# Order of the expert loads, and gate and up weights in blocks of their own, in the MoE loop of a hybrid backbone layer

### What does this kernel compute?

```python
h_lat = modulate(rmsnorm(x, norm2_g[l]), sh2, sc2).reshape(-1, D_MODEL)
f = hier_moe(h_lat, moe_w_group[l], ..., moe_w_gate[l], moe_w_up[l], moe_w_down[l])
x = x + gt2 * f.reshape(x.shape)
return rmsnorm(x, final_norm_g)

def hier_moe(h, w_group, b_group, w_expert, b_expert, w_gate, w_up, w_down):
    ...                                  # weights: top-1 group, top-2 experts in it
    for gi in range(MOE_GROUPS):
        sl = slice(gi * MOE_PER_GROUP, (gi + 1) * MOE_PER_GROUP)
        a = jnp.einsum('td,edf->tef', h, w_gate[sl])
        u = jnp.einsum('td,edf->tef', h, w_up[sl])
        act = jax.nn.silu(a) * u * weights[:, gi, :, None]
        out = out + jnp.einsum('tef,efd->td', act, w_down[sl])
```

### Which lines change?

Three things change in the loads of the experts. Gate and up get a block each for every buffer, instead of interleaved columns. Row p*8+t of a matrix now lies on partition p as its t-th piece, so that one partition's part of gate or up is 8 KB in a row both in DRAM and on the chip. And SyncE issues, after gate and up of tile j+2, the down weights of tile j+1 instead of those of j+2. The new order of rows has to hold for the activations too: VectorE writes the normed rows with their columns reordered, the router's weights are loaded in that order, and scale and shift pass through DRAM once to be reordered.

```diff
-        expert_slots = cut(ring, 0, 2, KT, 2 * HID)
+        expert_slots = cut(ring, 0, 2, 2, KT, HID)
...
-            load(wr[:, :, 0:4], moe_w_group[0].rearrange("(t p) n -> p t n", p=P), "in_router")
+            load(wr[:, :, 0:4], moe_w_group[0].rearrange("(p t) n -> p t n", t=KT), "in_router")
...
+            sp.wait_ge(s["dve_ada"], 17)
+            with nc.allow_non_contiguous_dma(reason="two vectors, put into another order"):
+                for n, v in enumerate((scale2, shift2)):
+                    sp.dma_start(mod_dram[n].rearrange("(t p) -> p t", p=P), v).then_inc(s["stored"], 16)
+            sp.wait_ge(s["stored"], 32)
+            for n, v in enumerate((scale2_row, shift2_row)):
+                load(v, mod_dram[n].rearrange("(p t) -> p t", t=KT), "in_vec")
...
-            def load_gate_up(j, m):
-                e = sp.value_load(expert_of[0:1, bass.ds(j, 1)], min_val=0, max_val=EXPERTS - 1)
+            def load_gate_up(e, m):
                 for n, w in enumerate((moe_w_gate, moe_w_up)):
-                    sp.dma_start(expert_slots[:, m, :, n * HID:n * HID + HID],
-                                 w[0, bass.ds(e, 1)].rearrange("e (t p) f -> p (e t) f", p=P)).then_inc(in_expert[m], 16)
-                return e
+                    sp.dma_start(expert_slots[:, m, n, :, :],
+                                 w[0, bass.ds(e, 1)].rearrange("e (p t) f -> p (e t) f", t=KT)).then_inc(in_expert[m], 16)
...
             for m in range(2):
                 sp.sem_inc(y_stored[m], 16)
-                load_down(load_gate_up(m, m), m)
+                e = expert(m)
+                load_gate_up(e, m)
+                if m == 0:
+                    load_down(e, m)
             pairs = sp.value_load(pair_count, min_val=8, max_val=16)
 
             with sp.Fori(0, pairs - 1) as i:
                 for m in range(2):
+                    e_next, e_down = expert(i * 2 + (m + 2)), expert(i * 2 + (m + 1))
                     sp.wait_ge(s["pe_au"], i * 2 + m + 1 + FREE)
-                    e = load_gate_up(i * 2 + m + 2, m)
-                    sp.wait_ge(s["pe_down"], i * 4 + 2 * m + 2 + FREE)
-                    load_down(e, m)
+                    load_gate_up(e_next, m)
+                    sp.wait_ge(s["pe_down"], i * 4 + (2 * m + FREE))
+                    load_down(e_down, 1 - m)
+            e_down = expert(pairs * 2 - 1)
+            sp.wait_ge(s["pe_down"], pairs * 4 + (FREE - 4))
+            load_down(e_down, 1)
...
-                dve.tensor_scalar(x1n[:, i, :], x1[:, i, :], rstd[:, i:i + 1], None, ALU.mult).then_inc(s["dve_x1n"], 1)
+                dve.tensor_scalar(x1n[:, i, :].rearrange("p (t q) -> p q t", t=KT), x1[:, i, :].rearrange("p (q t) -> p q t", t=KT),
+                                  rstd[:, i:i + 1], None, ALU.mult).then_inc(s["dve_x1n"], 1)
...
-                    last = mm(bank(m), slot_hT[:, m, k, :], expert_slots[:, m, k, :], k == 0, k == KT - 1)
+                    last = mm(bank(m), slot_hT[:, m, k, :], expert_slots[:, m, :, k, :], k == 0, k == KT - 1)
```

More of the change, by code:

```diff
@@ L131, in hybrid_flow_backbone @@
         shift1 = cut(small, 16, 2, KT)
+        scale2_row = cut(small, 248, KT)
+        shift2_row = cut(pk, 0, KT)
         scale2 = cut(small, 32, KT)
@@ L281, in hybrid_flow_backbone @@
         parts = cut(arena, 0, 4, 2, D)
+        mod_dram = nc.dram_tensor("second_mod", [2, D], F32, kind="Internal").ap()
         rows_dram = nc.dram_tensor("normed_rows", [T, D], F32, kind="Internal").ap()
@@ L433, in _ @@
             load(final_gain, final_norm_g.rearrange("(a d) -> a d", a=1).to_broadcast([P, D]), "in_res")
-            load(wr[:, :, 0:4], moe_w_group[0].rearrange("(t p) n -> p t n", p=P), "in_router")
-            load(wr[:, :, 4:20], moe_w_expert[0].rearrange("(t p) n -> p t n", p=P), "in_router")
+            load(wr[:, :, 0:4], moe_w_group[0].rearrange("(p t) n -> p t n", t=KT), "in_router")
+            load(wr[:, :, 4:20], moe_w_expert[0].rearrange("(p t) n -> p t n", t=KT), "in_router")
             load(wr_bias[:, 0:4], moe_b_group[0:1, :].to_broadcast([P, 4]), "in_router")
             load(wr_bias[:, 4:20], moe_b_expert[0:1, :].to_broadcast([P, 16]), "in_router")
+            sp.wait_ge(s["dve_ada"], 17)
[5 more added lines that the diff above has]
+                load(v, mod_dram[n].rearrange("(p t) -> p t", t=KT), "in_vec")
             w_out_k = w_out[0].rearrange("(t p) n -> p t n", p=P)
@@ L469, in _, with expert @@
                 sp.dma_start(rows_dram[i * P:i * P + P, :], x1n[:, i, :]).then_inc(rows_stored, 16)
-            def load_gate_up(j, m):
-                e = sp.value_load(expert_of[0:1, bass.ds(j, 1)], min_val=0, max_val=EXPERTS - 1)
+            def expert(j):
+                return sp.value_load(expert_of[0:1, bass.ds(j, 1)], min_val=0, max_val=EXPERTS - 1)
+            def load_gate_up(e, m):
                 for n, w in enumerate((moe_w_gate, moe_w_up)):
-                    sp.dma_start(expert_slots[:, m, :, n * HID:n * HID + HID],
-                                 w[0, bass.ds(e, 1)].rearrange("e (t p) f -> p (e t) f", p=P)).then_inc(in_expert[m], 16)
-                return e
+                    sp.dma_start(expert_slots[:, m, n, :, :],
+                                 w[0, bass.ds(e, 1)].rearrange("e (p t) f -> p (e t) f", t=KT)).then_inc(in_expert[m], 16)
             def load_down(e, m):
@@ L501, in _ @@
                 sp.dma_start(out[0, i * P:i * P + P, :], x1[:, i, :]).then_inc(s["stored"], 16)
-            sp.wait_ge(s["stored"], 16 * TT)
+            sp.wait_ge(s["stored"], 32 + 16 * TT)
         @block.gpsimd
@@ L797, in second_rows @@
                     act.activation(h2T[:, i % 2, kt, :], bank(4 + kt // 4, (kt % 4) * P, (kt % 4) * P + P), ACT.Identity,
-                                   bias=shift2[:, kt:kt + 1], scale=scale2[:, kt:kt + 1]).then_inc(s["act_hT2"], 1)
-            act.wait_ge(s["dve_ada"], 17)
+                                   bias=shift2_row[:, kt:kt + 1], scale=scale2_row[:, kt:kt + 1]).then_inc(s["act_hT2"], 1)
+            act.wait_ge(s["in_vec"], 16 * 13)
             sums = Steps(act, s["act_ssq2"])
@@ L823, in modulate @@
                     act.activation(slot_hT[:, m, kt, :], bank(2, kt * P, kt * P + P), ACT.Identity,
-                                   bias=shift2[:, kt:kt + 1], scale=scale2[:, kt:kt + 1]).then_inc(s["act_h"], 1)
+                                   bias=shift2_row[:, kt:kt + 1], scale=scale2_row[:, kt:kt + 1]).then_inc(s["act_h"], 1)
             def half_silu(j, m):
@@ L1265, in _ @@
             dve.wait_ge(s["in_x1"], 16)
+            dve.wait_ge(s["in_vec"], 16 * 13)
             def second_norm(i):
@@ L1405, in modulate @@
                 for kt in range(4, KT):
-                    dve.tensor_scalar(slot_hT[:, m, kt, :], bank(3, (kt - 4) * P, (kt - 3) * P), scale2[:, kt:kt + 1],
-                                      shift2[:, kt:kt + 1], ALU.mult, ALU.add).then_inc(s["dve_h"], 1)
+                    dve.tensor_scalar(slot_hT[:, m, kt, :], bank(3, (kt - 4) * P, (kt - 3) * P), scale2_row[:, kt:kt + 1],
+                                      shift2_row[:, kt:kt + 1], ALU.mult, ALU.add).then_inc(s["dve_h"], 1)
             def multiply(j, m):
```

### What did one profiled run look like?

One profiled execution on the slowest core, in us unless ns is written; L12 is line 12 of the kernel. 1 busy time (PEld: TensorE's weight loads), 2 busy tenths in 40 slices (PEclk: granted clock), 3 DMA queues, 4 the chain that ended last, 5 costly groups with the idle time before them and its releaser, 6 DMA issues. The chain is left out here.

```text
span 2057.6 us, 20376 instructions
## 1 busy us (share of the span) xinstructions
PE 1825.9 (89%) x7107; PEld 1173.8 (57%) x7107; DVE 831.7 (40%) x1533; ACT 371.7 (18%) x747; POOL 156.0 (8%) x235
## 2 busy tenths in 40 slices
PE   5789999998899999999999999999999668888880
PEld 1344456445566665978777777777785434434440
DVE  5771343434444432167644434344223422222226
ACT  0422100102322320035300101010004211111112
POOL 3500000000000010034200000000000010000003
PEclk9999999999999999889999999999999788999895
DMA  4350232462000000210121111121261087888776
GB/s 159 148 204 0 82 138 89 151 220 102 1 1 0 0 1 17 65 42 0 44 52 41 51 41 51 31 51 41 74 235 60 22 293 262 302 294 294 261 241 255
DMA packets 142629, 227.22 MB, mean 110 GB/s; under 512 B 10167, under 2 KB 105872, under 8 KB 140401
## 3 DMA queue, kind: packets, MB, share of 16 engines
q1 hardware_dynamic: 133361, 192.96, 28.4%
q0 software_dynamic: 5760, 20.97, 2.9%
q10 hardware_dynamic: 3456, 12.58, 1.5%
HBM read 205.54 MB, written 29.36 MB: 114 GB/s over the span
## 5 line engine op out<-in xcount | busy, mean ns | idle before, releaser
L1468 PE MATMUL psum<-arena 128*128 (+8 forms) x1752 | 318.5, 339 | 32.1 <-DVE arena L1384 8.5
L1468 PEld LDWEIGHTS psum<-arena 128*128 128x128 f32 (+2 forms) x1752 | 243.2, 189 | 103.4 <-issue 67.2
L1468 PE MATMUL psum<-ring,branches 128*128 128x512 f32 x512 | 250.3, 648 | 46.8 <-DMA ring<-in_moe_w_up_dram 43.7
L1468 PE MATMUL psum<-normed_parts,ring_parts 128*128 128x512 f32 x512 | 226.0, 441 | 0.1
L1468 PEld LDWEIGHTS psum<-ring,branches 128*128 128x128 f32 x512 | 104.6, 209 | 175.8 <-issue 173.3
L1468 PE MATMUL psum<-normed_parts,arena_parts 128*128 128x512 f32 x512 | 200.3, 391 | 0.0
L1468 PE MATMUL psum<-ring_parts 128*128 128x512 f32 x512 | 199.5, 390 | 0.0
L1468 PE MATMUL psum<-normed,ring 128*128 128x512 f32 (+1 forms) x416 | 174.2, 581 | 5.4 <-ACT branches L744 2.2
L1468 PEld LDWEIGHTS psum<-normed,ring 128*128 128x128 f32 x416 | 79.4, 191 | 99.5 <-issue 92.0
L1468 PE MATMUL psum<-arena,ring 128*128 128x256 f32 (+1 forms) x384 | 118.2, 470 | 13.4 <-DVE arena L943 6.1
L1468 PE MATMUL psum<-branches,arena 128*128 128x512 f32 x256 | 120.1, 591 | 0.0
(11 more groups left out here) (273 smaller groups left out, 1912.3 us busy)
## 6 DMA issues: line engine op xcount, KB each, us to landing
ring<-in_ada_w_dram SPq DMA_DIRECT2D x12, 2048.0 KB, 9.9
ring<-in_moe_w_gate_dram SPq DMA_DIRECT2D x24, 1024.0 KB, 9.9
ring<-in_moe_w_up_dram SPq DMA_DIRECT2D x24, 1024.0 KB, 12.3
arena<-in_moe_w_down_dram SPq DMA_DIRECT2D x24, 1024.0 KB, 8.4
ring<-in_w_in_dram SPq DMA_DIRECT2D x32, 512.0 KB, 3.9
expert_rows<-branches ACTq DMA_DIRECT2D x24, 512.0 KB, 6.9
ring<-in_forward_basis_dram SPq DMA_DIRECT2D x4, 2048.0 KB, 7.3
ring<-in_inverse_basis_dram SPq DMA_DIRECT2D x4, 2048.0 KB, 7.3
```

The lines of the kernel that those rows point to most:

```text
L1468: return pe.matmul(dst, lhsT, rhs, start=first, stop=last)
```

### How fast was the old version?

| | before |
|---|---|
| Median of 3 runs | 2067.07 us (2065.03 to 2071.69) |
| Profiled execution, its own time | 2059.41 us |
| Profiled execution, span | 2057.6 us |
| PE busy | 1825.9 us, 89% |
| Gate load, 1024 KB, median issue to landing (x24) | 9.9 us |
| Up load, 1024 KB (x24) | 12.3 us |
| Down load, 1024 KB (x24) | 8.4 us |
| Forward basis load, 2048 KB (x4) | 7.3 us |
| PE matmul 128x512, ring,branches (x512) | mean 648 ns |
| PE matmul 128x256, ring,normed (x320) | mean 430 ns |

### What did the forecast say?

The prediction took late up-weight loads, with TensorE and DMA nearly in balance, to bound the expert loop. From 2067 us it took 65 us of waits and low clock and added 3 us: 2005 us, range 1994 to 2026 us.

### Did it help?

Run time went down by 3.6%.

The changed kernel took 1991.46 us (median of 4 runs, 1988.46 to 1997.81), the kernel before 2067.16 us (2065.03 to 2071.69). The ratio is 0.9635, with a 95% interval of 0.9606 to 0.9664: 75.7 us less.

A forecast was written before the change was run, and what follows sets the result against it.

The forecast's parts named there:

- TensorE's own pace: Expert loop: a tile without a wait takes 11.5 us on TensorE, against 14.6 us each over 21 tiles.
- low clock and waits be gone: Expert loop: nearly all 43.7 us of up-weight waits should go, and the low clock that makes 16 matmuls take 8.82 us.
- 65 us of gain: Third to 24th tile: 21 x (14.6 - 11.5), about 65 us above TensorE's own pace, to be saved.
- 3 us more for short waits that stay and for the cost of the new writes: Added costs: 2 us for a few remaining waits, 1 us for the DRAM round trip and VectorE's reordered writes.
- The base of the sum: The 2067 us of the kernel before, from which the forecast subtracted 65 us and to which it added 3 us.
- The DMA engines are 83.7% busy ... 11.8 us for each tile, above TensorE's 11.5: Expert loads before: busy share over 240 us read as 11.8 us of DMA per tile, so long runs must quicken them.
- The count of 17 tiles: Expert loads before: 17 tiles taken as loaded in the 240 us window, giving 11.8 us of DMA each.
- The estimate of 10 to 10.5 us: Expert loads after: with long runs, DMA takes 10 to 10.5 us for each tile, below TensorE's pace.
- Gate and up do go out earlier: Expert loop: next tile's gate and up issue some 4.5 us earlier, with some 16 us between issue and need.
- The way to the other side: Gate and up matmuls: two-piece operand costs two 430 ns passes, 161 us more, 2166 us; slower was given 0.03.

### Why was the prediction wrong by a little, and its account by more?

**The main cause.** The kernel became 75.7 us faster (2067.16 to 1991.46 us) because of the order in which the loads are issued. The new order alone, with the old short runs, took 1990.92 us. The old order put a down load of 1 MB ahead of gate and up in the queue, and issued all three only after the down matmuls. With that late issue kept and only gate and up put ahead of down, the kernel took 2009.54 us; with down ahead it took 2063.24 us. So 53.7 us come from the place in the queue and 18.6 us from the earlier issue; the 3.9 us between 2063.24 and 2067.16 us are not clear of noise. The long runs aren't needed for it: added to the new order they changed nothing (1991.46 against 1990.92 us). With the old order they alone took the kernel to 2029.49 us, half of the gain: TensorE waited 24.1 us for up loads, which landed in at most 12.3 us (from 1700 to 1900 us), where those before took up to 14.5.

**How 2 us of landing time become 54 us.** At TensorE's full pace an up load that is issued after the down matmuls has some 11.3 us to land: in the changed kernel the down matmuls release SyncE at 1841.06, and the matmuls that would need such a load start at 1852.31. Behind a down load, up landed 13.9 us (median) after an issue that itself came 1.0 us behind that release; ahead of it, 11.6 us after an issue 0.5 us behind it. Against the 11.3 us that is 3.6 us too late or 0.8 us. With the new order up goes out at 1837.15 for the same 1852.31: 15.2 us, of which it needs 12.6 with short runs and 11.7 with long ones (medians). The waits of the kernel before, 1.9 to 5.6 us each, were also followed by TensorE's lower clock: behind each of the 11, its 16 gate and up matmuls took 8.7 to 9.8 us instead of 7.03, 23.9 us in all. Behind the waits of 0.6 to 1.5 us that were left with gate and up ahead of down they took 7.13 us at most. And while TensorE waits it frees no buffer, so the DMA engines run dry in turn, 285 GB/s instead of 369.

The Trainium skill says in "DMA: Bandwidth & Descriptors", section "Two DMAs through the same engine are not ordered", that descriptors within one queue of an engine start in order. The landing times agree: gate took 9.1 us ahead of down and 11.1 us behind it.

**Step by step.**

- That TensorE's own pace would be reached, and low clock and waits be gone, was right. The pace was 11.40 us a tile. Read as 11.5 it gave 65 us of gain where the stretch from the third tile to the 24th gave 67.5, and the 24th tile's low clock, 1.8 us, was left out.
- The sum had 3 us more for short waits that stay and for the cost of the new writes, and that term failed. No wait for an up load was left. The writes of the normed rows did grow from 0.75 to 1.36 us each, eight times, and what TensorE's weight loads waited for them went from 3.2 to 3.5 us. The end of the kernel took 0.5 us more.
- The base of the sum didn't fit the rows, and this is the largest term that failed. The gain was read from an execution of 2059.41 us and taken from a median of 2067 us. The changed kernel's median lies 3.0 us above its profiled execution, the median of the kernel before 7.7 us above its own. What fills these 4.7 us isn't in a trace. Longer waits for up loads are a possible reading: a kernel with the same late order had a span of 6.5 us more, with 48.1 us of waits against 43.7 and 2 us more of low clock behind them. The part ahead of the third tile gave 2.15 us; across all the kernels run the third tile started between 1681.4 and 1685.7 us, so that is taken for scatter. Together these steps are the 13.5 us between 2005 and 1991.5, and they led to a lower bound of 1994 that was too high.
- "The DMA engines are 83.7% busy ... 11.8 us for each tile, above TensorE's 11.5" failed. It made the short runs a limit. The count of 17 tiles doesn't fit its own row, as 50.81 MB are 16.2 tiles of 3.15 MB, which would make it 12.4 us for each. Either way it is a reading of busy time that doesn't hold: with short runs and the new order a tile takes 11.40 us at 368 GB/s. The estimate of 10 to 10.5 us for the changed kernel fared no better as a reading of busy time: its engines are busy 100% of the time at 11.40 us a tile, and still take 12% more bytes without a loss.
- Gate and up do go out earlier, by 4.3 us in the changed kernel's trace (4.5 had been said), with 15.2 us until up is needed (16 had been said). It is the smaller part of the cause, 18.6 us. That the down load no longer goes ahead of them, 53.7 us, wasn't in the account.
- The way to the other side, two passes for an operand in two pieces of 256 floats, didn't come: the 16 matmuls take 7.03 us with both layouts. Its price had no base either: 430 ns is the mean length of single matmuls of three widths that overlap one another. The 160 of 128x256 among them kept TensorE busy for 34.8 us, 0.22 us each, so two such passes are the 0.44 us of one pass of 128x512.

### What carries over to other kernels?

Where one queue feeds several buffers, sort the loads by the slack that each has until its use, and issue each when its buffer comes free; a load with 19 us to spare should not go ahead of one with 11. Here down weights issued at 1841.06 are needed at 1860.05 in the changed kernel's trace, up weights issued at that moment at 1852.31. Reckon what a wait costs with the low clock behind it: here 43.7 us of waits made the stretch 67.5 us longer. Don't take the DMA engines' busy share for their load: compare GB/s, or add bytes and see whether the time moves.

### What did the runs show of the hardware?

The busy share of the DMA engines did not tell how much more they could carry. It stood at 1.00 at 369 GB/s and at 1.01 to 1.02 at 415 GB/s, with the same layout. The Trainium skill, "Perfetto Trace Analysis", section "Identifying the Most-Contended Engine", advises to use the HBM utilization for DMA, since 16 engines make occupancy misleading; these two rows agree.

With 512 KB more for each tile, runs of 1 KB came to 393 GB/s in a loop that waited for its loads, and runs of 8 KB to at least 414, at least 5% apart, with down weights, gathers and stores in the mix. The issue of the short runs also held SyncE, 5.8 us for a down load, and may have its part in this. The Trainium skill, "DMA: Bandwidth & Descriptors", section "Specifications", has 512 B as the least transfer for the line rate. By it runs of 1 KB would be as quick as those of 8 KB; the loop with runs of 1 KB stayed at least 5% behind.

Whether a wait lowers the clock isn't told by its length alone in these rows: a wait of 1.97 us was followed by 7.11 us for the 16 gate and up matmuls in the kernel with the long runs and the old order, one of 1.93 us in the kernel before by 8.82 us, with the weight loads of some of them at 0.33 us instead of 0.19.
